# Moving the second index score of each step, the rope factor and the top-k picks in the input projection of a three-layer network

## The edit

In steps 5 to 10, ScalarE applies the relu of the step's second score at the end of the step instead of at its beginning, and VectorE adds it up behind the step's cut of weights and its sums of squares instead of ahead of them. ScalarE writes the rope factor of a key behind the step's Square and Copy instead of ahead of them. VectorE runs 6 picks a step in steps 7 to 17 and 4 in steps 18 and 19, instead of 8 in steps 7 to 12, 5 in steps 13 to 17 and 2 in 18 and 19: 74 of the 99 pieces in the projection instead of 77. TensorE's order of work is as it was.

```diff
--- before.py
+++ after.py
@@ -1427,7 +1427,7 @@
                 lam_m.inc(dve.tensor_tensor(tz(17), K(f"lam{li}", 2), K(f"lam{li}", 3), ALU.mult), li)
                 pick = choose(li)
                 for s in range(21):
-                    for i in scores_at(s):
+                    for i in scores_at(s)[0:1]:
                         score(li, i)
                     if s == 4:
                         cuts_to(n0 + 4)
@@ -1463,6 +1463,8 @@
                         query = gi % 2
                         bank.emptied(dve.tensor_scalar(cols, src, 1.0 if query else 1.0 / 64, 64 * EPS if query else EPS,
                                                        ALU.mult, ALU.add), key)
+                    for i in scores_at(s)[1:2]:
+                        score(li, i)
                     if gi is not None:
                         dve.wait_ge(*hroot((li, gi)))
                         if query:
@@ -1475,7 +1477,7 @@
                     if t is not None:
                         rope(li, t)
                     if 7 <= s < 20:
-                        for _ in range(8 if s < 13 else 5 if s < 18 else 2):
+                        for _ in range(6 if s < 18 else 4):
                             next(pick, None)
                 return pick
 
@@ -1923,17 +1925,8 @@
                     bank.emptied(act.activation(RL[i % 2][:, 0:n], bank.ap(key)[:, 0:n], ACT.Relu, scale=1.0 / 16), key)
 
                 for s in range(21):
-                    for i in scores_at(s):
+                    for i in scores_at(s)[0:1]:
                         relu(i)
-                    t = rope_at(s)
-                    if t is not None and is_key(t):
-                        gi, j = t // 4, 0 if t == 3 else t % 4
-                        act.wait_ge(*hrec((li, gi)))
-                        if t >= 10:
-                            act.wait_ge(*bank.full(("hbr", li, t - 2)))
-                        cols = rr(li, gi).rearrange("p (t h) -> p t h", t=4)[:, :, 2 * j:2 * j + 2]
-                        factor.inc(act.activation(RT[t % 2].rearrange("p (t h d) -> p t h d", t=4, h=2),
-                                                  bc(cols.unsqueeze(3), [128, 4, 2, 64]), ACT.Copy), (li, t))
                     if s == 2:
                         act.wait_ge(*bank.full(("lam", li)))
                         bank.emptied(act.activation(tz(18, 2), bank.ap(("lam", li))[:, 0:2], ACT.Exp), ("lam", li))
@@ -1958,10 +1951,21 @@
                             bank.emptied(act.activation(head_at(s), bank.ap(key), ACT.Copy, scale=K(f"g{HEADS[s][:2]}{li}", 0)), key)
                     elif s < 20 and s % 2:
                         cuts_to(n0 + 9 + (s - 16) // 2 + 2)
+                    t = rope_at(s)
+                    if t is not None and is_key(t):
+                        gi, j = t // 4, 0 if t == 3 else t % 4
+                        act.wait_ge(*hrec((li, gi)))
+                        if t >= 10:
+                            act.wait_ge(*bank.full(("hbr", li, t - 2)))
+                        cols = rr(li, gi).rearrange("p (t h) -> p t h", t=4)[:, :, 2 * j:2 * j + 2]
+                        factor.inc(act.activation(RT[t % 2].rearrange("p (t h d) -> p t h d", t=4, h=2),
+                                                  bc(cols.unsqueeze(3), [128, 4, 2, 64]), ACT.Copy), (li, t))
                     gi = {4: 0, 8: 1, 12: 2, 16: 3}.get(s)
                     if gi is not None:
                         cols = rr(li, gi).rearrange("p (t h) -> p t h", t=4)[:, :, 0:2 if gi == 0 else 8]
                         root(("hsum", li, gi), cols, hroot, (li, gi))
+                    for i in scores_at(s)[1:2]:
+                        relu(i)
 
             def gate(m, g):
                 key = ("gate", m, g)
```

## What the kernel has to compute

```python
proj = u @ w_in                       # 512 x 1024 by 1024 x 4548
qa, ka, va, qi, ki, wi, qb, kb, vb, gate_a, gate_b = jnp.split(proj, ...)
qa = apply_rope(rms_norm(qa, g_qa), cos, sin)     # ka, qb, kb alike
qi = apply_rope(qi, cos, sin); ki = apply_rope(ki, cos, sin)
...
rel = relu(einsum('bthd,bsd->bths', qi_block, ki))      # 4 index heads
iscore = einsum('bths,bth->bts', rel, wi_block)
iscore = where(causal, iscore, -inf)
_, sel = lax.top_k(iscore, 128)       # 512 // 4 keys for each query
```

## The kernel as it stood

| | before |
|---|---|
| median of 3 runs | 2755.05 us (2752.38 to 2757.61) |
| profiled execution | 2757.61 us, span 2756.3 us |
| TensorE matmul, busy over the span | 2588.3 us, 94% |
| VectorE, ScalarE busy over the span | 1462.2 us (53%), 1085.0 us (39%) |
| TensorE busy in 80 to 120 us | 40.0 of 40 us |
| TensorE busy in 120 to 150 us | 23.9 of 30 us |
| VectorE busy in 80 to 90, 90 to 100, 100 to 110 us | 6.7, 6.7, 9.5 us of 10 |
| VectorE busy in 110 to 150 us | 38.4 of 40 us |
| granted TensorE clock in 140 to 150 us | 0.83 |

### One profiled run, no edit

How to read it: one execution, slowest core, us unless ns; L and a number is a source line. 1 busy time by engine, 2 the same in 40 slices (tenths; PEclk the granted TensorE clock), 3 DMA queues, 4 the chain that set the end, 5 groups by cost and what they waited for, 6 DMA issues and landing times.

```text
span 2756.3 us, 35741 instructions
## 1 busy us (share of the span) xinstructions
PE 2588.3 (94%) x14616; PEld 1908.2 (69%) x14616; DVE 1462.2 (53%) x2520; ACT 1085.0 (39%) x1725; POOL 155.8 (6%) x133
## 2 busy tenths in 40 slices
PE   5999999999999989999999999999999989999777
PEld 4777677888877777777888877666766658733226
DVE  4787556545546698555646455445434525422227
ACT  3436544333334435654424233344322324233235
POOL 1410000000000320000000000000000000022210
PEclk9999999999999999999999999999999989899998
DMA  4322232223221332232232222312111124699991
GB/s 152 115 81 85 88 123 99 92 93 106 88 96 56 124 100 90 86 118 97 94 105 92 92 92 91 118 46 88 49 50 43 36 96 145 243 371 394 400 366 75
DMA packets 70283, 342.97 MB, mean 124 GB/s; under 512 B 11618, under 2 KB 12514, under 8 KB 37220
## 3 DMA queue, kind: packets, MB, share of 16 engines
q1 hardware_dynamic: 64996, 332.22, 33.8%
q0 software_dynamic: 5120, 8.40, 0.9%
HBM read 312.26 MB, written 28.31 MB: 124 GB/s over the span
## 4 chain that ended last, share of the span: by engine, by line
PE 79%; DVE 9%; SPq 4%; ACT 4%; DMA 3%; issue 2%; POOLq 0%; DVEq 0%; ACTq 0%
PE bank L900 15%; PE bank L902 15%; PE bank L901 15%; SPq L3356 4%; PE bank L1090 4%; PE bank L1091 3%; PE bank L1092 3%; PE bank L2326 2%; PE bank L3223 2%; PE bank L1134 2%; DVE wl L1345 1%; PE bank L1164 1%; PE bank L1154 1%; DMA raw<-in_WE 1%; PE bank L2313 1%
## 5 line engine op out<-in xcount | busy, mean ns | idle before, releaser
L900 PE MATMUL bank<-XH,wh 128*128 128x512 f32 x1328 | 526.9, 397 | 14.1 <-DVE XL L1386 9.9
L901 PE MATMUL bank<-XL,wh 128*128 128x512 f32 x1328 | 519.3, 391 | 0.0
L902 PE MATMUL bank<-XH,wl 128*128 128x512 f32 x1328 | 519.2, 391 | 0.0
L1345 DVE TENSOR_TENSOR wl<-raw,wh 128x2048 fp32r<-128x2048 f32 (+1 forms) x165 | 367.2, 2227 | 156.8 <-ACT wh L1867 156.7
L1867 ACT ACTIVATE wh<-raw 128x2048 fp32r<-128x2048 f32 (+1 forms) x165 | 303.5, 1841 | 176.9 <-DMA raw<-in_W 176.8
L900 PEld LDWEIGHTS bank<-XH,wh 128*128 128x128 f32 x1328 | 249.7, 188 | 89.7 <-DVE XL L1386 19.5
L902 PEld LDWEIGHTS bank<-XH,wl 128*128 128x128 f32 x1328 | 249.8, 188 | 53.9
L901 PEld LDWEIGHTS bank<-XL,wh 128*128 128x128 f32 x1328 | 250.2, 188 | 50.9 <-issue 0.2
L900 PE MATMUL bank<-arena_rounded,wh 128*128 128x512 f32 x576 | 229.4, 398 | 5.3 <-DVE arena_rounded L1581 3.2
L902 PE MATMUL bank<-arena_rounded,wl 128*128 128x512 f32 x576 | 228.4, 396 | 0.0
L901 PE MATMUL bank<-arena_rounded,wh 128*128 128x512 f32 x576 | 228.3, 396 | 0.0
(11 more groups left out here) (529 smaller groups left out, 3989.2 us busy)
## 6 DMA issues: line engine op xcount, KB each, us to landing
raw<-in_W SPq DMA_DIRECT2D x153, 1024.0 KB, 4.9
arena<-in_WE SPq DMA_DIRECT2D x31, 1024.0 KB
wh_full<-in_WE SPq DMA_DIRECT2D x15, 1024.0 KB
raw<-in_WE SPq DMA_DIRECT2D x15, 1024.0 KB
gsave<-scr SPq DMA_DIRECT2D x48, 256.0 KB
scr<-gsave SPq DMA_DIRECT2D x48, 256.0 KB, 3.9
XH_full<-in_WE SPq DMA_DIRECT2D x10, 1024.0 KB
XL_full<-in_WE SPq DMA_DIRECT2D x10, 1024.0 KB
```

The source lines that it names most:

```text
L900: pe.matmul(ps[0:c.stop - c.start, :], h[:, k, c], hi, start=i == 0, stop=False)
L901: pe.matmul(ps[0:c.stop - c.start, :], h[:, k, c], lo, start=False, stop=False)
L902: mm = pe.matmul(ps[0:c.stop - c.start, :], l[:, k, c], hi, start=False, stop=i == len(xs) - 1)
L1345: w_lo.inc(dve.tensor_tensor(wl[:, i % 3, 0:k], raw[:, i % 3, 0:k], wh[:, i % 3, 0:k].bitcast(F32), ALU.subtract), i)
```

## Timing with the edit

Run time went up by 1.3%.

| | before | after |
|---|---|---|
| median | 2755.64 us (2752.38 to 2757.61, 4 runs) | 2790.92 us (2785.03 to 2797.89, 4 runs) |
| profiled execution | 2757.61 us, span 2756.3 us | 2805.19 us, span 2803.8 us |
| ratio to before | | 1.0131, interval 1.0101 to 1.016 |

The kernel is slower by 35 us, 1.3%.

The account below looks back on a forecast made before the run. TensorE was taken to set the projection's pace until about 100 us, VectorE to be tighter from there. Per layer +16 - 9 = +7 us, less 1 for the clock; two layers, +12 us: 2767 us, range 2753 to 2781.

Parts of the forecast that it names:

- The main cause: First two layers' input projections: ScalarE empties the second score bank, or writes the key rope factor, only after Square and Copy.
- the new waits: Openings of steps 6, 8, 9, 10 and ends of 6, 13, 14, 15: eight TensorE waits of 1.9 us, 15 us per layer.
- square root: Step 8 of each projection: the root now ahead of the second relu adds about 1 us.
- the relief: 12 VectorE picks fewer by the end of step 12, 6.6 us, should remove nearly all 9 us of TensorE waiting per layer.
- the clock: In the stretch behind TensorE's earlier waits for VectorE, the clock of 0.83 may stay up: 1 us off per layer.
- old waits: From about 100 us TensorE waits for VectorE 3.1, 3.0 and 2.9 us, about 9 us per layer.
- The rival named in the prediction: VectorE limits the whole stretch, only fewer picks count: some 4 us per layer won, 2747 us; chance of faster 0.13.

## Review

### Why the prediction had the way right and the size wrong

The prediction was slower, 2767 us with 2753 to 2781 us. The kernel took 2790.9 us, and 2789.4 us when run again.

**The main cause was named rightly.** ScalarE runs its operations in the order of the program. The new order puts the second score's relu and the rope's factor behind Square and Copy of the tile that TensorE has just finished. TensorE needs the bank, or the factor, right then. So it waits eight times a layer, at most 1.9 us each. With ScalarE's order alone put back the kernel took 2754.5 us, ratio 1.0006 to before: the whole loss, the picks' share included, hangs on that order. With the two moves and the old picks it took 2778.3 us, +22.4 us; the factor's move alone cost 10.3 us, the score's 17.6 us.

**The size of the new waits was nearly right.** Square and Copy take 1.17 us from start to end, a relu about 0.5 us. The prediction had 15 us for eight waits a layer, 16 us with a square root that now runs ahead of a relu in step 8; measured were 14.6 us (7.5 for the factor, 7.1 for the relus), in the steps that it had named. The root delays the relu behind it by 0.12 us, not by 1 us.

**Two terms of the sum failed, the relief and the clock.** The prediction took 9 us of old waits a layer off and one more for the clock: +12 us in two layers. In the second profile of the kernel after, 31.9 us longer than before, TensorE's waits up to the attentions of the two layers grew, new less old, by 9.4 and 11.1 us where the prediction had 7 and 7, and the granted clock took 5.1 and 5.4 us more where it had one less each. So the waits explain 6.5 us of what was missing and the clock 12.5 us, the larger miss; waits and clock together are 31.0 of the 31.9 us.

**The relief: "those 9 us should nearly all go".** The prediction held that 12 top-k operations (picks) fewer on VectorE by step 12 would remove TensorE's three old waits. The 6.1 us of waits in steps 13 and 14 went, but the wait ahead of the attention did not. That wait ends with VectorE's last copies out of a bank (the attention begins 0.52 us after their start in each of the eight profiles), and ahead of them VectorE has nearly the same work, only five picks fewer: seven of the twelve come back in steps 13 to 18. With the new picks alone, TensorE arrived earlier and the wait grew from 2.9 to 6.4 us; the kernel gained nothing (2754.9 against 2753.4 us). In the kernel after it is still 3.9 us although TensorE comes there later: VectorE is late too, having stood idle 24 us waiting for late relus (1.5 us before). The relief was 9.0 - 3.9 = 5.1 us in the first layer and 7.3 - 4.2 = 3.1 us in the second, not 9. Net, the waits grew by 9.5 and 11.5 us instead of 7.

**The clock was forecast with the wrong sign**: one microsecond a layer was taken off, because the old waits of 3 us, behind which the granted clock read 0.83, would go. The kernel after lost more clock, not less. In the first projection the granted clock cost 1.7 us before, 3.8 us in one profile of the kernel after and 6.8 us in the other; in the second layer 1.7, 4.4 and 7.1 us. The loss goes with ScalarE's new order: in the first projection it was 3.8 to 8.6 us in the five profiles that have one or both of its moves, and 1.3 to 2.0 us in the three that have neither. The fall begins behind waits of under 2 us: 0.95 at 70 to 80 us and 0.88 at 80 to 90 us, where before had 1.00. The Trainium skill, "TensorE: Matmul & The Clock Gate", section "A second HAM failure mode: psum-queue depth-cycling", describes a kernel in which brief idle times between matmul groups make the clock go back and forth; the trace agrees: the two readings above are followed by 1.00 from 90 to 110 us and 0.83 from 110 to 120 us.

**The new number of picks was counted as a pure gain and is a loss here.** On the same chip the kernel took 2778.3 us with the two moves and the old picks, 2789.4 us with the new: 11.1 us. Of that, the wait ahead of the attention gives 1.8 and 1.7 us (3.8 instead of 2.0 and 2.1 us), and the attentions, into which three more picks of about 0.7 us each now fall, last 2.2 and 3.5 us longer from first to last score matmul. Those are 9.2 us; the rest is of the size of the clock's cost in the two projections, 1.8 us less in the first and 3.7 us more in the second, but that differs as much from one profile of a kernel to the next, so this split rests on one profile of each. Once TensorE waits for ScalarE, VectorE has idle time early in the projection, and the old picks filled some of it: from 100 to 140 us VectorE was busy 38.3 us before, 27.3 us with the two moves and the old picks, and 24.7 and 23.0 us in the two profiles with the new ones. With so much idle time, nothing is won by giving VectorE less to do there. That the filled idle time is why the old picks are faster was not tested by itself.

**The rival named in the prediction** (VectorE limits the stretch, so that the new waits cost nothing and 4 us a layer are won) did not hold: neither of ScalarE's two moves was free. Its first half holds for the relief: VectorE does set the start of the attention, and with the new picks alone nothing was gained (ratio 1.0004). That the first profile of the kernel after is another 16 us longer in the third layer is no effect that comes each time: in a second profile the same stretch had a granted clock of 0.90 instead of 0.63, and the kernel still took 2789.4 us.

The Trainium skill, "Perfetto Trace Analysis", section "Matmuls", asks that independent matmul groups take turns over different PSUM banks, so that emptying one overlaps the next group's matmuls. The trace shows what breaks that without a change of banks: the bank of the second score is the same as before, but its relu now stands behind the tile's own, and the overlap is lost, 1.6 to 1.9 us each time.

### What to carry to other kernels

On an engine that works in order, ask of each operation that frees a bank or hands over a factor what it now stands behind: put behind operations that wait for TensorE's newest tile, it made TensorE wait here for that tile's whole emptying, 1.6 to 1.9 us each time. Do not book the waits of TensorE for another engine as saved when that engine's load is only moved: follow it to the last copy ahead of the next stage, since the wait can come back there (3.5 of 6.1 us here). And where waits are added to a busy TensorE, add the clock: in the first layer here, waits plus lost clock gave the shift of the stage within 0.5 us in each profile with a move on ScalarE, and the clock's part was between 2.1 of 12.1 us and 5.1 of 6.7 us.

### What the runs showed of the hardware

Waits of at most 2.0 us each, about one a step, in a TensorE that was busy 8.1 to 8.4 of every 10 us from 70 to 120 us, went with a granted clock of 0.83 to 0.95 in some of those windows, where before had 1.00; from 90 to 110 us, equally busy, the clock read 1.00 in the first profile and 0.84 and 0.98 in the second. What brings it down in one window and not in another was not found. In two profiles of the same kernel the cost of this in one projection was 3.8 and 6.8 us, with TensorE's waits alike within 0.1 us. The same code in the third layer had a granted clock of 0.63 in one profile and 0.90 in another, over 50 us; what decides that was not found either.
